# Retention norm: one product each for mean and variance, after a sum on VectorE

## The chip, the cores and the metric

The kernel runs on one core of a Trainium2 chip. The metric is the device time of one execution in microseconds (us). The engines are named as in the profile: PE is TensorE's matrix products and PEld its weight loads, DVE is VectorE, ACT is ScalarE, POOL is GpSimd, SP is SyncE (here a queue of weight loads).

## What is computed

One layer of a decoder trunk, for 16 meta tokens, 256 prompt tokens and 8 single-token samples: a mixer (a convolution branch and a retention branch) and a mixture of 16 experts behind it. The change lies in the retention branch. It has four heads, each with 512 value features, and the output of each head is normalised over its features, token by token:

```
o, S_new = _retention(qh, kh, vh, S0.astype(jnp.float32), n_lead)
omu = jnp.mean(o, -1, keepdims=True)
ovar = jnp.mean(jnp.square(o - omu), -1, keepdims=True)
on = ((o - omu) * lax.rsqrt(ovar + EPS)).reshape(B, T, D_V) * ret_gn_g.astype(jnp.float32)
y_b = (on * jax.nn.silu(g_ret.astype(jnp.float32))).astype(h.dtype) @ w_ret_out
```

## The kernel before

Everything is kept with features on the 128 partitions and tokens along the row. There are 280 tokens (T), of which the last 264 are wanted (the slice `OUT`). A head's 512 features are four tiles of 128: `oT[:, 4 * h + et, OUT]` with `et` from 0 to 3.

Each engine has one instruction stream, written out by hand, and waits for the others by counting semaphores. All streams of the mixer walk the same list of units, `UNITS`: one unit is 128 output features of one of the mixer's weight matrices. For each unit ACT rounds the weights to a high half (`w_hi`, L702), DVE makes the low half as the difference (`w_lo`, L1012), and PE does 24 products (three for each of eight feature tiles, L1414). ACT and DVE prepare the unit two ahead (`hi(w + 2)`, `lo(w + 2)`, first thing in a unit). The units run in the order `glu`, `q`, `k`, `v`, `gret`, `ret`, `gate_b`, `gate_a`, `cout`, `wo`; the expert stage follows.

Beside the units from the sixth `v` unit on, 22 retention steps run (`STEP0 <= w < STEP0 + STEPS`), step k with its unit; head h takes up steps 4h to about 4h + 7. Within a step, each engine first serves the unit and then the step, in this order on PE: scores and transposes (k = 4h), outputs `o` (k = 4h + 1, L1533), the new prompt state (k = 4h + 2, L1543), the samples' outputs from the states (`samp_o`, L1452), two broadcast products `vb` (L1557) by which DVE updates two sample states (`S_ring`, `S_five`, L1184), the transposed sample outputs `ot` (k = 4h + 5, L1563), the mean `gm` (k = 4h + 6, L1571) and the variance `gv` (k = 4h + 7, L1578). The last steps of one head overlap the first ones of the next. The products `vb` of step 4h need `v_two`, which DVE makes at the start of that step (L1165).

The norm of head h:

- k = 4h + 5: ACT copies the samples' part of the outputs out of `ot` (L863); `oT` is then complete.
- k = 4h + 6: PE multiplies the four tiles of `oT` with a 128 x 128 matrix of 1/512, adding up in PSUM (`gm`). After the two state updates of the step, DVE subtracts that mean from the four tiles (L1194). ACT squares them into `gsq` (L870).
- k = 4h + 7: PE does the same four products on `gsq` (`gv`). ACT takes the square root (L876, with a load of its function table ahead of it), DVE the reciprocal (L1198), and after that DVE scales the four tiles (L1202).

DVE's order within a step is: `w_lo` of the unit two ahead; later on `on_lo` (L1077) and, in `gret` units, the gating (L1101); `v_two` and the masked scores (k = 4h); the state updates; the norm; then four steps of the convolution (`conv_steps`, L1048), which fill the stream at a fixed quota for each unit. PSUM has seven banks for rotating use: a product that opens a tile waits until the tile seven before it is read.

Of the kernel before, what the change touches and what calls it, by code (L numbers as in the profile page):

```python
# [23 lines left out]
OUT = slice(NMETA, T)  # L24
# [284 lines left out]
def build(nc, A, W, L, H2, YD, C, C2, O):  # L309
    f32, f32r = mybir.dt.float32, mybir.dt.float32r  # L310
    ALU, ACT, AX = mybir.AluOpType, mybir.ActivationFunctionType, mybir.AxisListType

    ctx = ExitStack()
    with ctx:
# [3 lines left out]
        def sem(name):  # L318
            return ctx.enter_context(nc.semaphore(name))
# [12 lines left out]
        rstd = sb("rstd", [128, T])  # L332
# [84 lines left out]
        oT, stT, yb, ga = R2["oT"], R2["stT"], R2["yb"], R2["ga"]  # L417
# [3 lines left out]
        qk, gsq, rot, S_five = R6["qk"], R6["gsq"], R7["rot"], R7["S_five"]  # L421
# [4 lines left out]
        def cst(name):  # L426
            at, k = CON[name]
            return con[:, at:at + k]
# [31 lines left out]
        qk_ready, qm_ready, oc_ready, osq_ready, std_ready = (sem(n) for n in ("qk_ready", "qm_ready", "oc_ready", "osq_ready", "std_ready"))  # L460
        y_ready, yhi_ready, ylo_ready = sem("y_ready"), sem("yhi_ready"), sem("ylo_ready")
        m_ready, mhi_ready, mlo_ready = sem("m_ready"), sem("mhi_ready"), sem("mlo_ready")
        cc_ready, csq_ready, cz_ready, chi_ready, clo_ready, csig_ready = (sem(n) for n in ("cc_ready", "csq_ready", "cz_ready", "chi_ready", "clo_ready", "csig_ready"))
        conv_step, osb_ready, rot_ready, x2_ready = sem("conv_step"), sem("osb_ready"), sem("rot_ready"), sem("x2_ready")
        ex_ready, d_ready, member_ready, pos_ready = (sem(n) for n in ("ex_ready", "d_ready", "member_ready", "pos_ready"))
        ssq_ready, std2_ready, wrg_ready, h2_ready, A_ready = (sem(n) for n in (
# [22 lines left out]
        def seen(e, name):  # L489

            e.wait_ge(tile_ready, TILE[name][0] + 1)

        def evacuated(e, name):

            _, f, k = TILE[name]
            e.wait_ge(act_freed if f == "A" else dve_freed, k)
# [498 lines left out]
        def _(dve):  # L995
# [76 lines left out]
            for w in range(NMIX):  # L1072
# [5 lines left out]
                if w > FIRST["cout"] and w <= FIRST["cout"] + 8:  # L1078
                    f = w - 1 - FIRST["cout"]
                    dve.wait_ge(mhi_ready, f + 1)  # L1080
                    dve.tensor_tensor(m_lo[:, f, OUT], yb[:, f, OUT], m_hi[:, f, OUT].bitcast(f32), ALU.subtract).then_inc(mlo_ready, 1)
                if s in ("q", "k") and i % 2 == 1:

                    p = (0 if s == "q" else 4) + i // 2
# [28 lines left out]
                if s == "wo":  # L1113
# [6 lines left out]
                    if i == 4:  # L1120
# [5 lines left out]
                        b = bank(("lg", 0))  # L1126
# [7 lines left out]
                if w in (6, 7):  # L1134
# [3 lines left out]
                    for f in range(4 * (w - 6), 4 * (w - 6) + 4):  # L1138
# [6 lines left out]
                                      axis=AX.X, op=ALU.add))  # L1145
# [13 lines left out]
                    last.then_inc(qm_ready, 1)  # L1159
                if STEP0 <= w < STEP0 + STEPS:  # L1160
                    k = w - STEP0
                    if k < 16 and k % 4 == 0:
                        h = k // 4
                        dve.wait_ge(vhi_ready, h + 1)
                        dve.tensor_tensor(v_two[32:56, h % 2, :], v_tok[0:24, 2, h * DV:(h + 1) * DV], v_two[0:24, h % 2, :].bitcast(f32),  # L1165
                                          ALU.subtract).then_inc(vlo_ready, 1)
                    if k < 16 and k % 4 == 0:
                        h = k // 4
                        seen(dve, ("score", h))
                        b = bank(("score", h))  # L1170
                        dve.tensor_tensor(P[:, NMETA:272], b[:, NMETA:272], mask[:, h, NMETA:272], ALU.mult)
                        dve.tensor_tensor(P[:, 272:416], b[:, 272:416], mask[:, h, 0:144], ALU.mult)
                        free(dve.tensor_tensor(P[0:16, 416:432], b[0:16, 416:432], mask[0:16, h, 0:16], ALU.mult))
                    if k < 16:

                        h = k // 4
                        for j in range(2):
                            smp = 2 * (k % 4) + j
                            dve.wait_ge(S_scaled, 2 * k + j + 1)
                            seen(dve, ("vb", k, j))  # L1180
                            for dt in range(2):
                                st = state(2 * k + j)[:, dt, :]
                                f = 2 * h + dt
                                ins = dve.scalar_tensor_tensor(out=st, in0=bank(("vb", k, j))[:, :],  # L1184
                                                               scalar=kT[:, f, TP + smp:TP + smp + 1], in1=st,
                                                               op0=ALU.mult, op1=ALU.add)
                            free(ins)
                    if k >= 6 and (k - 6) % 4 == 0 and k <= 18:
                        h = (k - 6) // 4
                        seen(dve, ("gm", h))  # L1190
                        evacuated(dve, ("ot", h))
                        mb = bank(("gm", h))[:, OUT].rearrange("p (a t) -> p a t", a=1).broadcast_to([128, 4, N])
                        v = oT[:, 4 * h:4 * h + 4, OUT]
                        free(dve.tensor_tensor(v, v, mb, ALU.subtract))  # L1194
                    if k >= 7 and (k - 7) % 4 == 0 and k <= 19:
                        h = (k - 7) // 4
                        evacuated(dve, ("gv", h))
                        link(dve.reciprocal(rstd[:, OUT], rstd[:, OUT]))  # L1198
                        rb = rstd[:, OUT].rearrange("p (a t) -> p a t", a=1).broadcast_to([128, 4, N])
                        v = oT[:, 4 * h:4 * h + 4, OUT]  # L1200
                        dve.wait_ge(osq_ready, h + 1)
                        dve.tensor_tensor(v, v, rb, ALU.mult).then_inc(std_ready, 1)  # L1202
                        dve.wait_ge(std_ready, h + 1)
# [27 lines left out]
            b = bank(("lg", 1))  # L1231
# [46 lines left out]
            b = bank(("pos",))  # L1278
            psrc = b[:, 0:3 * NE].rearrange("p (t e) -> p t e", t=3)
            for c in range(2):  # L1280
                dve.tensor_tensor(prod[:, c, 0:2, :], psrc[:, 0:2, :], o12[:, c, 0:2, :], ALU.mult)
                ins = dve.tensor_tensor(prod[0:8, c, 2, :], psrc[0:8, 2, :], o12[0:8, c, 2, :], ALU.mult)
# [110 lines left out]
        def _(pe):  # L1393
# [11 lines left out]
            def done(ins):  # L1405
                ins.then_inc(tile_ready, 1)
# [12 lines left out]
            for f in range(KT):  # L1419
                b = opened(("xt", f))  # L1420
                for tt, (t0, nt) in enumerate(TOKENS):
                    pe.wait_ge(xs_ready, tt + 1)
                    ins = pe.transpose(b[:, t0:t0 + nt], xs_tok[0:nt, tt, f * 128:(f + 1) * 128], ident[0:nt, 0:nt])
# [32 lines left out]
            for w in range(NMIX):  # L1456
# [42 lines left out]
                if STEP0 <= w < STEP0 + STEPS:  # L1499
# [65 lines left out]
                        done(ins)  # L1565
                    if k >= 6 and (k - 6) % 4 == 0 and k <= 18:
                        h = (k - 6) // 4
                        evacuated(pe, ("ot", h))
                        b = opened(("gm", h))
                        for et in range(4):  # L1570
                            ins = pe.matmul(b[:, OUT], cst("mean_v"), oT[:, 4 * h + et, OUT], start=et == 0, stop=et == 3)  # L1571
                        done(ins)
                    if k >= 7 and (k - 7) % 4 == 0 and k <= 19:
                        h = (k - 7) // 4
                        pe.wait_ge(osq_ready, h + 1)
                        b = opened(("gv", h))
                        for et in range(4):
                            ins = pe.matmul(b[:, OUT], cst("mean_v"), gsq[:, et, OUT], start=et == 0, stop=et == 3)  # L1578
                        done(ins)
                    if k in (20, 21):  # L1580
                        q = k - 20
                        evacuated(pe, ("m", FIRST["q"] - 1))
# [149 lines left out]
```

## Time and profile before

| what | value |
| --- | --- |
| time, median of 3 runs | 849.36 us (848.87 to 849.75) |
| the profiled execution: its own time, its span | 851.0 us, 849.1 us |
| busy: PE, DVE, ACT | 768.2, 654.7, 503.2 us |
| mean granted clock of PE | 0.961 of full speed |

The span goes from the first to the last instruction of the profiled execution. The busy times of the engines overlap each other. The chain of work that ended last is followed back from the end: at each step to what released an instruction, or to the one before it on its engine. Granted clock is the part of PE's full speed (2.4 GHz) that it was given; the other level is half of that.

### The profile page before, as it was taken

Reading aid. Unit: us, or ns where it says so; the run is one execution under the profiler, and the core shown is the slowest. Engines: PE = TensorE matmul, PEld = TensorE weight load, DVE = VectorE, ACT = ScalarE, POOL = GpSimd, SP = SyncE. Lnnn points to the kernel's source line nnn. Section 1 sums busy time; section 2 is a strip of 40 time slices with the busy share of each in tenths; the row PEclk is TensorE's granted clock in tenths of the full one; section 3 lists DMA queues with packets and bytes.
Section 4 is the critical chain, followed back from the end, with each engine's and each line's share of the span. In section 5 each row is a group of like instructions: output and inputs, shape, how many; then the busy total and the mean of one; then the engine's idle time right before and its main releaser. Section 6 shows DMA issues by size and latency. Waiting matters only on the chain.

```text
span 849.1 us, 11991 instructions
## 1 busy us (share of the span) xinstructions
PE 768.2 (90%) x4718; PEld 664.8 (78%) x4718; DVE 654.7 (77%) x863; ACT 503.2 (59%) x628; POOL 97.4 (11%) x117
## 2 busy tenths in 40 slices
PE   3989999999998998799999894799999999999980
PEld 2989999676766687799989884688888888888860
DVE  4498999576767699796557576499899898998845
ACT  6334446465756565335485352478887878788742
POOL 0100000243332300000001000111111111110100
PEclk9999999999998999899999996699999999999995
DMA  8845454699886734355346544499999999999924
GB/s 310 304 188 200 153 192 171 210 318 300 286 278 227 256 140 146 110 198 195 105 149 211 221 149 178 160 325 368 377 383 364 369 354 371 362 369 349 364 86 165
DMA packets 38852, 211.46 MB, mean 249 GB/s; under 512 B 7502, under 2 KB 7758, under 8 KB 18924
## 3 DMA queue, kind: packets, MB, share of 16 engines
q1 hardware_dynamic: 23268, 165.39, 52.9%
q0 software_dynamic: 15088, 43.91, 15.1%
q10 hardware_dynamic: 432, 1.31, 0.4%
q8 instruction: 40, 0.66, 0.3%
q14 instruction: 24, 0.20, 0.1%
HBM read 193.45 MB, written 30.53 MB: 264 GB/s over the span
## 4 chain that ended last, share of the span: by engine, by line
PE 76%; DVE 14%; ACT 3%; DMA 3%; issue 2%; POOL 0%; SPq 0%; POOLq 0%; DVEq 0%; ACTq 0%
PE bank L1642 31%; PE bank L1414 31%; DVE w_lo L1012 3%; DVE conv L1048 3%; PE bank L1543 3%; PE bank L1533 2%; PE bank L1632 2%; DVE S_ring L1184 1%; PE bank L1452 1%; PE bank L1557 1%; DVE rstd L1198 1%; ACT w_hi L702 1%; PE bank L1664 1%; DMA x_tok<-tokens 1%; DMA S_ring<-in_state_ret 1%
## 5 line engine op out<-in xcount | busy, mean ns | idle before, releaser
L1414 PE MATMUL bank<-h_hi,w_hi 128*128 128x264 f32 (+1 forms) x640 | 191.3, 299 | 11.5 <-DVE w_lo L1012 8.9
L1414 PE MATMUL bank<-h_lo,w_hi 128*128 128x264 f32 (+1 forms) x640 | 186.4, 291 | 0.0
L1414 PE MATMUL bank<-h_hi,w_lo 128*128 128x264 f32 (+1 forms) x640 | 186.3, 291 | 0.0
L1017 DVE TENSOR_TENSOR ring_lo<-raw,ring_hi 128x2048 fp32r<-128x2048 f32 x72 | 164.2, 2289 | 26.8 <-ACT ring_hi L709 26.6
L1012 DVE TENSOR_TENSOR w_lo<-raw,w_hi 128x1024 fp32r<-128x1024 f32 x112 | 136.7, 1221 | 50.9 <-ACT w_hi L702 50.8
L702 ACT ACTIVATE w_hi<-raw 128x1024 fp32r<-128x1024 f32 x112 | 117.8, 1052 | 75.9 <-PE bank L1414 75.6
L709 ACT ACTIVATE ring_hi<-raw 128x2048 fp32r<-128x2048 f32 x72 | 138.2, 1920 | 22.4 <-PE bank L1642 22.4
L1414 PEld LDWEIGHTS bank<-h_hi,w_hi 128*128 128x128 f32 x640 | 123.0, 192 | 18.0 <-DVE w_lo L1012 11.3
L1414 PEld LDWEIGHTS bank<-h_lo,w_hi 128*128 128x128 f32 x640 | 123.0, 192 | 0.3
L1414 PEld LDWEIGHTS bank<-h_hi,w_lo 128*128 128x128 f32 x640 | 122.7, 192 | 0.0
L1048 DVE SCALAR_TENSOR_TENSOR conv<-u,vec,conv 128x256 f32<-128x256 f32 x240 | 100.9, 478 | 0.2
L1642 PE MATMUL bank<-ring_hi,x_hi 128*128 128x512 f32 x192 | 77.0, 401 | 1.4 <-DVE x_lo L1320 1.4
L1642 PE MATMUL bank<-ring_hi,x_lo 128*128 128x512 f32 x192 | 76.1, 396 | 0.0
L1642 PE MATMUL bank<-ring_lo,x_hi 128*128 128x512 f32 x192 | 76.0, 396 | 0.0
L1184 DVE SCALAR_TENSOR_TENSOR S_ring<-bank,kT,S_ring 128x512 f32<-128x512 f32 x52 | 35.7, 744 | 32.7 <-PE bank L1557 32.7
L1017 DVE TENSOR_TENSOR w_lo<-raw,w_hi 128x2048 fp32r<-128x2048 f32 x24 | 55.0, 2290 | 7.5 <-ACT w_hi L709 7.2
L709 ACT ACTIVATE w_hi<-raw 128x2048 fp32r<-128x2048 f32 x24 | 46.1, 1919 | 9.5 <-PE bank L1642 5.1
L665 POOL DMA_INDIRECT y_rows<-Y,idx x16 | 23.6, 1473 | 182.0 <-ACT Y L979 182.0
L1642 PEld LDWEIGHTS bank<-ring_hi,x_hi 128*128 128x128 f32 x192 | 36.7, 191 | 9.5 <-DVE x_lo L1320 1.8
L1642 PEld LDWEIGHTS bank<-ring_lo,x_hi 128*128 128x128 f32 x192 | 36.8, 191 | 8.1
L1642 PEld LDWEIGHTS bank<-ring_hi,x_lo 128*128 128x128 f32 x192 | 36.8, 192 | 7.7
L1414 PE MATMUL bank<-on_hi,w_hi 128*128 128x264 f32 x128 | 37.6, 294 | 4.7 <-DVE w_lo L1012 4.7
(253 smaller groups left out, 1441.7 us busy)
## 6 DMA issues: line engine op xcount, KB each, us to landing
raw<-weights SPq DMA_DIRECT2D x152, 1024.0 KB, 7.0
S_ring<-in_state_ret POOLq DMA_DIRECT2D x26, 512.0 KB, 6.1
out_ret_sample<-S_ring POOLq DMA_DIRECT2D x26, 512.0 KB, 6.3
S_five<-in_state_ret POOLq DMA_DIRECT2D x6, 512.0 KB, 5.7
out_ret_sample<-S_five POOLq DMA_DIRECT2D x6, 512.0 KB, 4.8
out_ret_prompt<-S_out POOLq DMA_DIRECT2D x8, 256.0 KB, 5.4
yy<-y_rows SPq DMA_DIRECT2D x2, 1024.0 KB, 5.9
xT<-tokens_t POOLq DMA_DIRECT2D x1, 1056.0 KB, 19.3
```

The source lines that it names most:

```text
L665: pool.indirect_dma_start(YD, bass.IndirectOffsetOnAxis(ap=idx[:, NE + e:NE + e + 1], axis=0), Y[:, e % 2, :], None, bounds_check=2 * N - ...
L702: act.activation(part_view(w_hi, w), raw_view(w), ACT.Copy).then_inc(hi_ready, 1)
L709: act.activation(ring_view(ring_hi, k), raw[raw_slot(c)][:, :].rearrange("p (k n) -> p k n", k=4), ACT.Copy).then_inc(chunk_hi, 1)
L1012: dve.tensor_tensor(part_view(w_lo, w), raw_view(w), part_view(w_hi, w).bitcast(f32), ALU.subtract).then_inc(lo_ready, 1)
L1017: dve.tensor_tensor(ring_view(ring_lo, k), raw[raw_slot(NCM + k)][:, :].rearrange("p (k n) -> p k n", k=4), ring_view(ring_hi, k).bitcast( ...
L1048: dve.scalar_tensor_tensor(out=out, in0=src, scalar=w_t, in1=out, op0=ALU.mult, op1=ALU.add).then_inc(conv_step, 1)
L1184: ins = dve.scalar_tensor_tensor(out=st, in0=bank(("vb", k, j))[:, :], scalar=kT[:, f, TP + smp:TP + smp + 1], in1=st, op0=ALU.mult, op1=A ...
L1414: ins = pe.matmul(out, a[:, k, cols], b[:, k0 + k, :], start=first and k == 0 and j == 0, stop=last and k == ks - 1 and j == 2)
L1533: ins = pe.matmul(b[:, f0:TP], v_tok[0:nt, tt, e0:e0 + 128], P[0:nt, col + f0 - t0:col + TP - t0], start=tt == 0, stop=tt == 2)
L1543: ins = pe.matmul(b[:, :], k_tok[0:nt, tt, dt * 128:(dt + 1) * 128], v_tok[0:nt, tt, h * DV:(h + 1) * DV], start=tt == 0, stop=tt == 2)
L1632: ins = pe.transpose(b[:, f * 128:(f + 1) * 128], xg[:, e % 2, at_f:at_f + 128], ident)
L1642: ins = pe.matmul(out, a[:, kk, :], b[:, kk, :], start=first and kk == 0 and j == 0, stop=last and kk == 3 and j == 2)
```

## The change

DVE now adds up a head's four feature tiles itself, into one tile of 128 x 264, and PE multiplies that one tile by the matrix of 1/512. This is done for the mean (from `oT` into the first tile of `gsq`, ahead of the state updates of step 4h + 6) and for the variance (from `gsq` into `rstd`, ahead of the state updates of step 4h + 7). Each sum is one reduction that reads the four tiles of a token one after another, that is with a stride of one row of 280 tokens. A new semaphore, `osum_ready`, lets PE wait for the sums. The first sum waits for ACT's copy of `ot`, and, from the second head on, for the last reader of `gsq`; the second waits for ACT's squares.

```diff
--- before.py
+++ after.py
@@ the DVE stream, at the start of the retention step
                     k = w - STEP0
+                    if k >= 6 and (k - 6) % 4 == 0 and k <= 18:
+                        h = (k - 6) // 4
+                        evacuated(dve, ("ot", h))
+                        if h >= 1:
+                            seen(dve, ("gv", h - 1))
+                            dve.wait_ge(osq_ready, h)
+                        dve.tensor_reduce(out=gsq[:, 0, OUT], in_=oT[:, 4 * h:4 * h + 4, OUT].rearrange("p f t -> p t f"), axis=AX.X,
+                                          op=ALU.add).then_inc(osum_ready, 1)
+                    if k >= 7 and (k - 7) % 4 == 0 and k <= 19:
+                        h = (k - 7) // 4
+                        dve.wait_ge(osq_ready, h + 1)
+                        dve.tensor_reduce(out=rstd[:, OUT], in_=gsq[:, :, OUT].rearrange("p f t -> p t f"), axis=AX.X,
+                                          op=ALU.add).then_inc(osum_ready, 1)
                     if k < 16 and k % 4 == 0:
@@ the PE stream
                     if k >= 6 and (k - 6) % 4 == 0 and k <= 18:
                         h = (k - 6) // 4
-                        evacuated(pe, ("ot", h))
+                        pe.wait_ge(osum_ready, 2 * h + 1)
                         b = opened(("gm", h))
-                        for et in range(4):
-                            ins = pe.matmul(b[:, OUT], cst("mean_v"), oT[:, 4 * h + et, OUT], start=et == 0, stop=et == 3)
-                        done(ins)
+                        done(pe.matmul(b[:, OUT], cst("mean_v"), gsq[:, 0, OUT], start=True, stop=True))
                     if k >= 7 and (k - 7) % 4 == 0 and k <= 19:
                         h = (k - 7) // 4
-                        pe.wait_ge(osq_ready, h + 1)
+                        pe.wait_ge(osum_ready, 2 * h + 2)
                         b = opened(("gv", h))
-                        for et in range(4):
-                            ins = pe.matmul(b[:, OUT], cst("mean_v"), gsq[:, et, OUT], start=et == 0, stop=et == 3)
-                        done(ins)
+                        done(pe.matmul(b[:, OUT], cst("mean_v"), rstd[:, OUT], start=True, stop=True))
```

## Rows read from the trace of the kernel before

**Rows 1.** The page: busy us of each engine; the chain by engine.

```profile
PE 768.2 (90%) x4718; PEld 664.8 (78%) x4718; DVE 654.7 (77%) x863; ACT 503.2 (59%) x628; POOL 97.4 (11%) x117
...
PE 76%; DVE 14%; ACT 3%; DMA 3%; issue 2%; POOL 0%; SPq 0%; POOLq 0%; DVEq 0%; ACTq 0%
```

**Rows 2.** Stretches: length, busy us of PE, PEld, DVE, ACT, POOL, clock, DMA.

```profile
303.00:322.00 19.00, 17.02 (x126) 15.95 (x125) 18.04 (x32) 12.51 (x22) 0.84 (x2) 1.00 0.38 116
322.00:344.00 22.00, 14.82 (x114) 13.82 (x112) 22.00 (x47) 9.49 (x19) 0.24 (x1) 0.96 0.41 146
344.00:414.00 70.00, 70.00 (x556) 69.90 (x557) 53.91 (x95) 29.04 (x39) 0.00 (x0) 0.96 0.52 177
```

**Rows 3.** The chain from 236 to 304 us: start, us, what.

```profile
248.34 0.95 ACT w_hi L702
...
251.44 2.72 DVE S_ring L1184 x4
...
260.56 0.69 DVE v_two L1165
...
262.57 5.15 PE bank L1414 x24
...
274.92 3.01 PE bank L1414 x24
```

**Rows 4.** DVE's timeline, heads 0 and 2: start, us, instruction, [idle before <-releaser].

```profile
202.63 2.73 DVE L1184 SCALAR_TENSOR_TENSOR S_ring<-bank,kT,S_ring 128x512 f32<-128x512 f32 x4 [5.38 <-PE bank L1557]
...
209.57 1.23 DVE L1012 TENSOR_TENSOR w_lo<-raw,w_hi 128x1024 fp32r<-128x1024 f32 x1 [1.46 <-ACT w_hi L702]
...
213.35 1.79 DVE L1198 RECIPROCAL rstd<-rstd 128x264 f32<-128x264 f32 x1
...
285.17 1.41 DVE L1184 SCALAR_TENSOR_TENSOR S_ring<-bank,kT,S_ring 128x512 f32<-128x512 f32 x2 [5.51 <-PE bank L1557]
```

**Rows 5.** PE's timeline at head 0's mean: the eight instructions, and the next unit.

```profile
202.69 2.05 PE L1571 MATMUL bank<-oT,con 128*128 128x264 f32 x8
204.38 0.49 PE L1414 MATMUL bank<-h_hi,w_hi 128*128 128x280 f32 x1
```

**Rows 6.** Three lines' instructions: ns min/median/max, first and last start, shapes.

```profile
L1144 DVE TENSOR_REDUCE csamp<-stT x2: 1153/1154/1155, 45.9 to 51.9; 128x32 f32<-128x960 f32 x2
...
L1158 DVE COPY qm<-qT x8: 168/173/176, 129.8 to 130.4; 128x8 f32<-128x8 f32 x8
...
L1304 DVE CAST most_i<-most x1: 149/149/149, 527.8 to 527.8; 128x1 int32<-128x1 f32 x1
```

**Rows 7.** PE's timeline between heads, and a stretch as in rows 2.

```profile
220.13 0.69 PE L1557 MATMUL bank<-v_two,pick 56*128 56x512 f32 x2 [1.62 <-DVE v_two L1165]
...
249.29 2.05 PE L1578 MATMUL bank<-gsq,con 128*128 128x264 f32 x8
...
261.39 1.19 PE L1557 MATMUL bank<-v_two,pick 56*128 56x512 f32 x2 [3.82 <-DVE v_two L1165]
...
260.00:264.00 4.00, 2.61 (x9) 2.00 (x10) 3.66 (x9) 3.94 (x7) 0.04 (x1) 0.53 0.85 296
```

**Rows 8.** DVE's and ACT's timelines at the norm of head 3.

```profile
308.79 1.24 DVE L1194 TENSOR_TENSOR oT<-oT,bank 128x1056 f32<-128x1056 f32 x1
...
312.13 1.23 DVE L1012 TENSOR_TENSOR w_lo<-raw,w_hi 128x1024 fp32r<-128x1024 f32 x1 [0.51 <-ACT w_hi L702]
...
313.96 0.49 DVE L1101 SCALAR_TENSOR_TENSOR oT<-oT,vec,sg 128x264 f32<-128x264 f32 x1
314.83 1.80 DVE L1198 RECIPROCAL rstd<-rstd 128x264 f32<-128x264 f32 x1 [0.38 <-ACT rstd L876]
...
310.07 1.08 ACT L870 ACTIVATE gsq<-oT 128x1056 f32<-128x1056 f32 x1 [4.15 <-DVE oT L1194]
...
313.02 1.28 ACT L876 ACT_TABLE_LOAD   x1
314.31 0.48 ACT L876 ACTIVATE rstd<-bank,con 128x264 f32<-128x264 f32 x1
```

More of the change, by code:

```diff
@@ L463, in build @@
         cc_ready, csq_ready, cz_ready, chi_ready, clo_ready, csig_ready = (sem(n) for n in ("cc_ready", "csq_ready", "cz_ready", "chi_ready", "clo_ready", "csig_ready"))
+        osum_ready = sem("osum_ready")
         conv_step, osb_ready, rot_ready, x2_ready = sem("conv_step"), sem("osb_ready"), sem("rot_ready"), sem("x2_ready")
```

## The prediction

> **What bounds the kernel now.** I read the page's totals first [rows 1]: TensorE (PE) is 90% busy and makes up 76% of the chain of work that ended last, VectorE (DVE) 77% and 14%. By that alone, less PE work and more DVE work would be a good exchange. But the change lies in one stage, the retention steps, so I read the busy time stretch by stretch next [rows 2]. From 303 to 322 us DVE is busy 18.04 of 19 us, from 322 to 344 all of the 22, while PE works 14.82 of 22. Only from 344 on is PE busy without a gap, 70.00 of 70. The end of the retention stage therefore belongs to DVE, and what DVE is late at 344 the kernel is late at its end: PE then has no idle time in which to catch up.
>
> In the earlier heads the bound changes within a head. The chain [rows 3] runs through PE up to the `vb` product of step 6 of a head, then through DVE and ScalarE (ACT): centring, square, the next weight half `w_hi`, `w_lo`, state updates, reciprocal, scaling, the next `w_lo`, `v_two`; then PE's `vb` product of the next head's first step, which waits for that `v_two`. DVE's timeline [rows 4] shows the same from the other side: it idles 5.38 us (head 0) and 5.51 us (head 2) before the state updates of step 6, but only 1.46 us before the `w_lo` of step 7, and nothing from there to the reciprocal. The mean and variance products of PE stand beside this, not in it.
>
> **The change, part by part.**
>
> *PE loses three of four products, eight times.* The eight PE instructions of one mean (four products, two instructions each) hold PE from 202.69 until the next unit starts at 204.38 [rows 5], 1.69 us; two of them hold it 0.42, so 1.27 us less per product and 10 us in all. Where it falls, it shortens nothing by itself: the mean product runs while DVE does the state updates that the centring waits behind in the same queue (202.63 to 205.28), and behind the variance product DVE still has `w_lo` and the state updates to do [rows 4]. In heads 0 to 2 I cost this gain at zero; PE only comes 1.3 us earlier to a wait.
>
> *One sum of DVE.* The trace has no reduction that reads with a stride of a whole row. Two rows bound it [rows 6]. Contiguous, 960 elements took 1.154 us (L1144); 1056 take 1154 x 1056/960 = 1.27 us. Strided, the copies of L1158 read `qT` at the row stride that `oT` has, and write with a stride too: 8 elements took 173 ns against 149 for one element (L1304), 3.4 ns an element, by which 1056 would take 0.15 + 3.6 = 3.8 us. The ends are far apart. The read pattern is that of L1158, but half of its excess may be the strided write, which the sum has not; halfway between 1.04 and 3.4 is 2.2 ns. I take two steps of 1.04 ns an element, 0.15 + 1056 x 2.08 = 2.35 us, and keep 1.27 and 3.8 for the range.
>
> The Trainium skill, "Advanced Engine Details and Errata", section "SBUF Cachelines", says that an access which goes to another 16-byte line each time pays a penalty, which two hits on a line would absorb; it gives no size. It speaks against this change, whose reduction takes its elements a row apart; by it the 1.27 us end is out, and L1158 agrees as far as eight elements can.
>
> *First sum of heads 0 to 2: hidden.* It stands in DVE's queue ahead of the state updates of step 6, and waits for ACT's copy of `ot`, a step earlier. Behind it wait the state updates, the PE products that read the states, and GpSimd's stores. It falls in the 5.38 to 5.51 us of idle time [rows 4], which covers even 3.8 us: zero. Without that cover it would cost its 2.35 us.
>
> *Second sum of heads 0 to 2: on the path.* It stands between the `w_lo` of step 7 and its state updates, where DVE does not idle [rows 4]: all of the state updates, the reciprocal and `v_two` move by 2.35 us. It adds a wait to PE too: the variance product now waits for it, and the 24 products of the next unit wait behind that one. Head 0: DVE passes `w_lo` at 210.7, the sum ends at 213.1, the product and the square root with its table load (1.28 + 0.48 [rows 8]) end at 215.8, the state updates at 215.7; the reciprocal moves from 213.35 to 215.85. PE has stood for 4.6 us.
>
> *What the stall does to TensorE's clock.* In this trace the one idle gap between two heads that was 3.82 us long was followed by a granted clock of 0.53 (the 1.2 GHz level), and the next unit took 5.15 us against 3.01 at full clock; behind the gap of 1.62 us the `vb` products took 0.69 us, behind that of 3.82 us 1.19 [rows 3, 7]. The new stalls are longer than 3.82, so I expect the low clock just behind the variance product. Head 1 before: the variance product starts at 249.29, and PE is ready for the next `vb` at 261.39 - 3.82 = 257.57, 8.3 us later [rows 7]; with two instructions for eight and one unit at the low clock that becomes 8.3 - 1.3 + 2.1 = 9.1. Head 0 so comes to its `vb` at 213.1 + 9.1 = 222.2, or up to 0.5 later since its unit has more columns and transposes behind it; the delayed `v_two` allows it at 220.13 + 2.5 = 222.6. I take 222.7, 2.6 us late. Head 1: the second sum runs from 251.44, where the state updates start now, to 253.8, and PE, ready at 248.0, waits for it 5.8 us; it is ready for `vb` at 262.9, and `v_two` allows it at 263.5, so the old gap of 3.82 us closes and with it goes the low clock *behind* it. From there 0.69 + 3.01 us end at 267.2 against 262.57 + 5.15 = 267.72 [rows 3]: 0.5 us won back.
>
> *Heads 2 and 3: DVE all the way.* From head 2's second sum on, nothing idles on DVE for longer than half a microsecond, save where the new waits make it. Up to the centring of head 3 (308.79 [rows 8]): 2.35 for head 2's second sum and 0.25 for its late square root and the `w_hi` behind it; 2.35 for head 3's first sum, which here has no idle time under it; and 0.9 for its product, which DVE now has to wait for (semaphore and two instructions at low clock): 5.85. From centring to reciprocal it took 314.83 - 308.79 = 6.04 us, DVE's own work there hidden beside ACT's. Now it is one chain: centring and square 2.35 (308.79 to 311.15), `w_hi` 0.95 [rows 3], `w_lo` and `on_lo` 1.85 (312.13 to 313.96), scaling 0.45, second sum 2.35, product 0.7, table load and root 1.8, together 10.45: 4.4 more. Heads 2 and 3: 10.3 us.
>
> *Sum:* 2.6 - 0.5 + 10.3 = 12.4 us. The profiled execution took 851.0 us around a span of 849.1, and becomes 863.4 around 861.5. It is 1.6 us above the median of the runs shown, 849.36; against that median I forecast 849.36 + 12.4 = **861.8 us**.
>
> **The rivals.**
>
> *Contiguous price.* The stride costs nothing and a sum takes 1.27 us. Head 0 then loses 1.8 (the stall is 3.5 us, the clock still falls), head 1 wins back 1.7, head 3's centring comes 3.4 late and its reciprocal 3.3 more: 6.8, 856.2 us. If the clock doesn't fall in head 0, or the old gap of head 1 survives with its low clock, it is 855.5 to 858.5. For it speaks L1144, the same operation; against it L1158.
>
> *L1158's full price.* A sum takes 3.8 us; five of them stand on the path, so 1.45 x 5 = 7.3 more: 869 us.
>
> *The other side: PE's pace decides.* If the two sums both lay under idle time of DVE, and PE's own queue were what the next head waits for, the 10 us that PE saves would come off: 839 us. It decides at one place, step 7 between `w_lo` and the state updates: DVE would have to idle there for at least as long as a sum takes. The rows show none in head 0 [rows 4]. Every `vb` row between heads shows PE waiting for DVE [rows 7], which speaks against it too.
>
> *Nothing comes of it.* The products are pulled out of a stretch where PE waits, and the second sum takes the place of waiting that ACT's root would impose anyway: within 0.2%. Against it: between state updates and reciprocal of head 0 no wait is shown [rows 4], and the reciprocal of head 3 waits only 0.38 us for the root [rows 8].
>
> **How the numbers follow.** Forecast 0.52; contiguous price 0.33; full price of L1158 0.05; slower by some other way 0.03; PE's pace 0.04; nothing 0.03. The range goes from 854.5, under the contiguous case with its spread, to 866, over the forecast with some 4 us for the clock and for a sum a little dearer than 2.35; it leaves out the full price, the other side, nothing, and the edges of the first two. This kernel's three runs lie within 0.1% of each other, so 0.2% (1.7 us) is about what can be told from no change: faster 0.04, same 0.04, slower 0.92.
>
> **What would show it.** Right: the sums at 2.3 to 2.4 us; the first one of heads 0 to 2 inside DVE's idle time before the state updates; the second directly behind `w_lo`, with PE's variance product released by it after 4 to 6 us of idling; a granted clock of about 0.5 just behind those products and none behind the `vb` of head 2's first step; head 3's reciprocal 2 + 10.4 us later than 314.83; DVE full from there to the start of the `ret` units, and that start late by the same 12 us, which stay to the end. Wrong: sums at 1.2 to 1.3 us (then 856); DVE idling between `w_lo` and the second sum, which would mean that it waits for ACT's square and costs more than its own time; or PE without idle time at the variance product, which would mean that DVE was ahead and the 10 us of PE are real.

## The result, and the profile after

The changed kernel took 862.52 us (median of 4 runs, 859.40 to 864.04) beside 849.56 for the kernel before (4 runs, 848.87 to 850.75): a ratio of 1.0118, 95% interval 1.0079 to 1.0157. It is slower by 13.0 us in this series. In a later one it took 862.80 (6 runs) beside 854.22 (23 runs): 1.0105, interval 1.0058 to 1.0151, or 8.6 us. The changed kernel came out alike; the kernel before did not, and why is told below.

The profiled execution took 864.04 us around a span of 862.2. The totals on its page and the chain by engine answer to [rows 1]:

```profile
PE 769.1 (89%) x4670; PEld 667.2 (77%) x4670; DVE 669.6 (78%) x871; ACT 503.4 (58%) x628; POOL 97.3 (11%) x117
...
PE 77%; DVE 15%; ACT 4%; issue 2%; DMA 2%; SPq 0%; POOLq 0%; DVEq 0%; ACTq 0%
```

PE has 48 instructions fewer and is yet busy 0.9 us longer: in this pair of traces the lower clock took back what the products saved. (In a second trace of before, below, PE is busy 774.2 us.) DVE has eight instructions more and 14.9 us more work.

Stretches of the changed kernel, with the columns of [rows 2]: first the norm of head 3, then up to the `ret` units, then those; the last three, of four us or less, stand at the variance products of heads 0 and 1 and behind the `vb` of step 12.

```profile
306.00:334.00 28.00, 21.19 (x133) 20.25 (x132) 24.37 (x38) 14.70 (x25) 0.00 (x0) 0.82 0.24 80
334.00:357.00 23.00, 17.29 (x133) 16.66 (x132) 23.00 (x50) 12.29 (x25) 1.07 (x2) 0.94 0.43 147
357.00:427.00 70.00, 70.00 (x555) 69.71 (x555) 52.70 (x92) 28.63 (x38) 0.00 (x0) 0.97 0.51 178
214.60:218.00 3.40, 3.35 (x13) 3.14 (x14) 3.40 (x5) 2.06 (x4) 1.79 (x3) 0.54 0.75 304
256.00:260.00 4.00, 2.76 (x10) 2.56 (x11) 4.00 (x6) 2.92 (x5) 1.21 (x2) 0.50 0.56 213
264.00:268.00 4.00, 3.50 (x27) 1.83 (x26) 3.94 (x9) 3.10 (x7) 0.73 (x1) 1.00 0.76 247
```

The picture of [rows 2] is there again, later: DVE full up to the `ret` units (23.00 of 23), then PE full (70.00 of 70). In the norm of head 3, where DVE had been busy 18.04 of 19 us, it now idles 3.63 of 28, and 2.66 of these it waits for what is made of its own sums (0.81 and 1.85, below).

DVE's timeline at the norm of head 0 (columns of [rows 4]):

```profile
204.59 2.73 DVE L1198 SCALAR_TENSOR_TENSOR S_ring<-bank,kT,S_ring 128x512 f32<-128x512 f32 x4 [3.32 <-PE bank L1571]
...
211.52 1.23 DVE L1013 TENSOR_TENSOR w_lo<-raw,w_hi 128x1024 fp32r<-128x1024 f32 x1 [1.46 <-ACT w_hi L703]
212.66 1.93 DVE L1174 TENSOR_REDUCE rstd<-gsq 128x264 f32<-128x1056 f32 x1
214.52 1.40 DVE L1198 SCALAR_TENSOR_TENSOR S_five<-bank,kT,S_five 128x512 f32<-128x512 f32 x2
...
217.15 1.79 DVE L1212 RECIPROCAL rstd<-rstd 128x264 f32<-128x264 f32 x1
```

The first sum (not shown; at 199.3) has gone into the idle time before the state updates, which fell from 5.38 [rows 4] to 3.32 us. The second sum stands between `w_lo` and the state updates, with nothing idle around it, and moves all that follows by its own length.

PE's timeline at the four variance products (L1589), at the `vb` of steps 8 and 12, the first ones of heads 2 and 3 (L1571), and at the first `ret` unit:

```profile
214.65 1.25 PE L1589 MATMUL bank<-rstd,con 128*128 128x264 f32 x2 [4.25 <-DVE rstd L1174]
...
223.94 0.70 PE L1571 MATMUL bank<-v_two,pick 56*128 56x512 f32 x2 [0.41 <-DVE v_two L1179]
...
257.24 1.25 PE L1589 MATMUL bank<-rstd,con 128*128 128x264 f32 x2 [5.41 <-DVE rstd L1174]
...
266.92 0.70 PE L1571 MATMUL bank<-v_two,pick 56*128 56x512 f32 x2 [0.51 <-DVE v_two L1179]
...
298.62 1.25 PE L1589 MATMUL bank<-rstd,con 128*128 128x264 f32 x2 [5.14 <-DVE rstd L1174]
...
324.39 1.25 PE L1589 MATMUL bank<-rstd,con 128*128 128x264 f32 x2 [3.17 <-DVE rstd L1174]
...
355.30 0.56 PE L1428 MATMUL bank<-on_hi,w_hi 128*128 128x264 f32 x1 [4.69 <-DVE w_lo L1013]
```

PE waits 18 us in all for the second sums (4.25 + 5.41 + 5.14 + 3.17). The clock falls behind those waits (0.54 and 0.50 in the stretches above) and no longer behind the `vb` of step 12, where 3.82 us of idle time [rows 7] have become 0.51 and the clock is 1.00. In the chain (start, us, what) the unit behind that `vb`, 5.15 us in [rows 3], is back at:

```profile
267.62 3.10 PE bank L1428 x24
```

DVE's timeline at the norm of head 3, which answers to [rows 8]:

```profile
314.08 1.93 DVE L1169 TENSOR_REDUCE gsq<-oT 128x264 f32<-128x1056 f32 x1
316.82 1.25 DVE L1208 TENSOR_TENSOR oT<-oT,bank 128x1056 f32<-128x1056 f32 x1 [0.81 <-PE bank L1584]
...
320.18 1.23 DVE L1013 TENSOR_TENSOR w_lo<-raw,w_hi 128x1024 fp32r<-128x1024 f32 x1 [0.52 <-ACT w_hi L703]
...
322.41 1.93 DVE L1174 TENSOR_REDUCE rstd<-gsq 128x264 f32<-128x1056 f32 x1
326.19 1.80 DVE L1212 RECIPROCAL rstd<-rstd 128x264 f32<-128x264 f32 x1 [1.85 <-ACT rstd L877]
```

and ACT's beside it:

```profile
321.73 1.28 ACT L877 ACT_TABLE_LOAD   x1
325.68 0.48 ACT L877 ACTIVATE rstd<-bank,con 128x264 f32<-128x264 f32 x1 [2.67 <-PE bank L1589]
```

Both sums of head 3 are on the path, and each is followed by a wait for PE's product of it (0.81, and 1.85 with the root). The load of the function table begins ahead of the second sum and is over before that sum is.

**A ruler for the experiments.** Every trace was measured at three instructions of PE: the `vb` of step 6, where the norm of head 0 begins (202.03 us before, 203.99 after), the `vb` of step 14, where that of head 2 begins (284.57, 287.56), and the first `ret` unit (343.93, 355.30). "Heads 0 and 1" is the stretch between the first two, "heads 2 and 3" the one between the last two (whose norms they are), the "stage" both together. The three rows of the kernel before:

```profile
202.03 0.73 PE L1557 MATMUL bank<-v_two,pick 56*128 56x512 f32 x2
...
284.57 0.72 PE L1557 MATMUL bank<-v_two,pick 56*128 56x512 f32 x2
...
343.93 0.56 PE L1414 MATMUL bank<-on_hi,w_hi 128*128 128x264 f32 x1 [4.69 <-DVE w_lo L1012]
```

In the kernel before the two stretches take 82.54 + 59.36 = 141.90 us, after 83.57 + 67.74 = 151.31. Of the 13.15 us between the two spans (849.08 and 862.23), then, 9.4 lie in the stage, 2.0 ahead of it and 1.8 behind it.

### The profile page after: what moved, and what is told of

The parts are those of the page before. It is cut to its first block, busy times and chain, and to the rows that moved or that the text cites. A ratio compares the mean times of both kernels' runs of the same rounds, so it can differ in the third digit from the quotient of the medians.

```text
span 862.2 us, 11906 instructions
## 1 busy us (share of the span) xinstructions
PE 769.1 (89%) x4670; PEld 667.2 (77%) x4670; DVE 669.6 (78%) x871; ACT 503.4 (58%) x628; POOL 97.3 (11%) x117
## 4 chain that ended last, share of the span: by engine, by line
PE 77%; DVE 15%; ACT 4%; issue 2%; DMA 2%; SPq 0%; POOLq 0%; DVEq 0%; ACTq 0%
PE bank L1428 32%; PE bank L1652 31%; PE bank L1557 3%; DVE w_lo L1013 3%; DVE conv L1049 2%; PE bank L1547 2%; PE bank L1642 2%; PE bank L1466 1%; DVE S_ring L1198 1%; PE bank L1571 1%; ACT w_hi L703 1%; DVE rstd L1174 1%; PE bank L1674 1%; DMA x_tok<-tokens 1%; PE bank L1437 1%
## 5 line engine op out<-in xcount | busy, mean ns | idle before, releaser
L1428 PE MATMUL bank<-h_hi,w_hi 128*128 128x264 f32 (+1 forms) x640 | 195.6, 306 | 8.9 <-DVE w_lo L1013 6.1
L1428 PE MATMUL bank<-h_lo,w_hi 128*128 128x264 f32 (+1 forms) x640 | 190.3, 297 | 0.0
L1428 PE MATMUL bank<-h_hi,w_lo 128*128 128x264 f32 (+1 forms) x640 | 190.0, 297 | 0.0
L1428 PEld LDWEIGHTS bank<-h_hi,w_hi 128*128 128x128 f32 x640 | 127.2, 199 | 14.6 <-DVE w_lo L1013 7.7
L1428 PEld LDWEIGHTS bank<-h_lo,w_hi 128*128 128x128 f32 x640 | 127.0, 198 | 0.6
L1428 PEld LDWEIGHTS bank<-h_hi,w_lo 128*128 128x128 f32 x640 | 126.7, 198 | 0.0
```

Of the source, the lines that this page charges most:

```text
L1428: ins = pe.matmul(out, a[:, k, cols], b[:, k0 + k, :], start=first and k == 0 and j == 0, stop=last and k == ks - 1 and j == 2)
```

## The experiments

The theory was that of the prediction: DVE's path sets the stage, so each sum costs its own length wherever no idle time lies under it, and PE's saving lies in its waits. Against it stood that the reduction itself is not what costs (the new waits and the clock behind them are), and that PE sets the pace.

**Both kernels again.** No edit.

> The kernel before once more, for a second trace. In the changed kernel's trace the granted clock of TensorE also fell at 57 us and at 522 us, where the change touches nothing, and about 2.5 us were lost at each by the landmarks on both sides. If these falls come by chance, a second trace of the kernel before shows its landmarks up to the retention steps and in the router differing by up to 2.5 us from the first one, while the stretch from the vb product of step 6 (202.0 us) to the first ret unit (343.9 us) stays at 141.9 us within 0.5. If the change causes them, nothing of this moves and the whole span stays within 0.5 us of 849.1.

> The changed kernel once more, for a narrower interval and a second trace. Theory A: 862 us within 1.5; the stretch from the vb product of step 6 to the first ret unit again 151.3 us (9.4 more than before) within 0.5, and what the whole time has above or below 849.4 + 9.4 = 858.8 comes from the clock before and behind that stretch. If the falls at 57 and 522 us belong to the change, they are in this trace again at both places.

The changed kernel repeats: heads 0 and 1 in 83.62 us, heads 2 and 3 in 67.72, stage 151.34. The kernel before does not, against what was expected: heads 2 and 3 in 59.37, but heads 0 and 1 in 84.51 instead of 82.54. Its profiled run took 856.65 us, 5.65 more than the first one. Stretches of this second trace of before, the first just behind the `vb` of step 8, the second 56 us into the kernel:

```profile
222.00:226.00 4.00, 3.38 (x17) 3.07 (x18) 3.97 (x9) 3.45 (x5) 1.22 (x3) 0.79 0.83 287
56.00:62.00 6.00, 4.97 (x26) 4.97 (x27) 5.62 (x9) 0.03 (x1) 0.00 (x0) 0.72 0.27 78
```

and of the first one, at the same two places:

```profile
220.00:224.00 4.00, 3.87 (x27) 3.56 (x28) 3.99 (x9) 2.99 (x4) 1.40 (x2) 1.00 0.82 289
56.00:62.00 6.00, 5.79 (x45) 5.79 (x46) 6.00 (x13) 1.06 (x1) 0.00 (x0) 1.00 0.39 127
```

The idle gaps ahead of these stretches are the same in both (1.62 us at the `vb`; 2.59 and 2.57 us near 56 us), the clock behind them is not. Each fall costs about 2 us. So the kernel before has no single time, and 849.36 was near its lower end: in the three later series its median was 852.25 to 854.38, its runs 848.24 to 857.77. The fall near 56 us is in 11 of the 13 traces, with and without the change (the second trace of the changed kernel lacks it), and is no part of it. The stage of before stands at 141.90 or 143.88 us, so the change costs 9.4 us or 7.5 there. The dearer stage of before is the commoner one: of the four traces with 1.6 us of idle time ahead of the `vb` of step 8, three show the fall behind it, with 84.4 to 84.6 us for heads 0 and 1 (the other two of them are in the last table below). By these traces, then, 7.5 us is the more usual price, and the first trace of before, from which the prediction was made, is the exception.

**The stride taken out.** Each sum reads as many elements and writes as many, but adds four neighbouring tokens in place of four feature tiles, so that the sums are no longer those of a token's features. First sum (the second in the same way on `gsq` into `rstd`):

```diff
-dve.tensor_reduce(out=gsq[:, 0, OUT], in_=oT[:, 4 * h:4 * h + 4, OUT].rearrange("p f t -> p t f"), axis=AX.X,
+dve.tensor_reduce(out=gsq[:, 0, OUT].rearrange("p (f t) -> p f t", f=4),
+                  in_=oT[:, 4 * h:4 * h + 4, OUT].rearrange("p f (t g) -> p f t g", g=4), axis=AX.X,
```

> The changed kernel with the same reduction, 264 groups of four, 1056 elements, but over four neighbouring tokens in place of the four tiles of one token, so that it reads contiguously; the norm is therefore computed from the wrong sums, all else is the same. If the stride makes the sum dear (my step), it takes 1.25 to 1.3 us instead of 1.93, and the kernel is 3 to 4 us faster than the changed one (858 to 860 us). If short groups of four do (a fixed cost for each of the 264 results, 6.7 ns each), it stays at 1.9 us and the time at 862.5 us within 1.5.

Median 858.99 us (10 runs), 3.8 less than the changed kernel of the same series. Its two sums by line (ns min/median/max, first and last start, shapes):

```profile
L1169 DVE TENSOR_REDUCE gsq<-oT x4: 1241/1248/1255, 198.7 to 311.4; 128x264 f32<-128x1056 f32 x4
...
L1175 DVE TENSOR_REDUCE rstd<-gsq x4: 1244/1246/1246, 212.5 to 319.3; 128x264 f32<-128x1056 f32 x4
```

and those of the changed kernel:

```profile
L1169 DVE TENSOR_REDUCE gsq<-oT x4: 1929/1940/1948, 199.3 to 314.1; 128x264 f32<-128x1056 f32 x4
...
L1174 DVE TENSOR_REDUCE rstd<-gsq x4: 1929/1930/1941, 212.7 to 322.4; 128x264 f32<-128x1056 f32 x4
```

The stride alone costs 0.68 us a sum; groups of only four elements cost nothing (1.25 us against the 1.27 worked out from L1144 [rows 6]). Five sums at 0.68 are 3.4 us; the stage went from 151.34 to 147.71, 3.6 less.

**The sum by two additions.** Two tiles onto two, then one onto one, contiguous all the way (the second sum; the first one in the same way, from `oT` into `gsq`):

```diff
-dve.tensor_reduce(out=rstd[:, OUT], in_=gsq[:, :, OUT].rearrange("p f t -> p t f"), axis=AX.X,
-                  op=ALU.add).then_inc(osum_ready, 1)
+link(dve.tensor_tensor(gsq[:, 0:2, OUT], gsq[:, 0:2, OUT], gsq[:, 2:4, OUT], ALU.add))
+dve.tensor_tensor(rstd[:, OUT], gsq[:, 0, OUT], gsq[:, 1, OUT], ALU.add).then_inc(osum_ready, 1)
```

> The changed kernel with each sum made by two additions (first two tiles onto two, 528 columns, then 264 columns) in place of the strided reduction; VectorE reads whole rows. By the rows for such additions a sum should take 0.55 + 0.43 + 0.05, about 1.05 to 1.15 us instead of 1.93. Theory A (VectorE's own path, five sums on it): five times 0.8 less, so 4 us faster than the changed kernel, about 858.5 us, and 5 to 5.5 us less between the vb product of step 6 and the first ret unit if head 3's waits shrink too. Theory B (PE's stalls and the low clock behind them set the loss): the stalls stay above 3 us and the clock still falls, so within 1.5 us of the changed kernel, 861 to 864 us.

Median 857.62 us (12 runs), 5.2 less than the changed kernel, and still 1.0050 of the kernel before (1.0024 to 1.0076). DVE's timeline of this kernel at head 0:

```profile
213.68 0.70 DVE L1174 TENSOR_TENSOR gsq<-gsq 128x528 f32<-128x528 f32 x1
214.42 0.43 DVE L1175 TENSOR_TENSOR rstd<-gsq 128x264 f32<-128x264 f32 x1
214.77 1.40 DVE L1198 SCALAR_TENSOR_TENSOR S_five<-bank,kT,S_five 128x512 f32<-128x512 f32 x2
```

From the start of the sum to the state updates it is 1.09 us, against 214.52 - 212.66 = 1.86 in the changed kernel; five times the difference is 3.9, and the stage is 3.4 shorter (147.98), where 5 to 5.5 had been expected. Head 0 gains nothing: its stretch from the `vb` of step 6 to that of step 8 takes 20.05 us against 19.95, and PE does not idle at its end (why is shown below, at the variance alone). The same norm at a better price is still a loss, since five sums remain on the path.

**Each half alone.** The mean by a sum with the variance as before, and the other way round; the block of the other sum is taken out of DVE's stream and its four products are put back, with the waits that belong to them (left out here):

```diff
 only_mean: DVE without the second sum; PE's variance product again
+for et in range(4):
+    ins = pe.matmul(b[:, OUT], cst("mean_v"), gsq[:, et, OUT], start=et == 0, stop=et == 3)
 only_var: DVE without the first sum; PE's mean product again
+for et in range(4):
+    ins = pe.matmul(b[:, OUT], cst("mean_v"), oT[:, 4 * h + et, OUT], start=et == 0, stop=et == 3)
```

> Only the mean goes through one sum and one product; the variance keeps its four products. Theory A: the sums of heads 0 to 2 lie in idle time of VectorE and cost nothing; head 3's sum (1.93 us) and the product that is then waited for (0.8 us) are on the path, so 2 to 3 us slower than before, 851.5 to 852.5 us; the old gap of 3.8 us in PE and the low clock behind it stay in head 1. Theory B (PE's new stalls cost the time): PE has only one new stall, in head 3, so within 1 us of before.

> Only the variance goes through one sum and one product; the mean keeps its four products. Theory A: each of the four second sums is on the path: 1.9 in head 0, 1.9 less the 2.6 us of low clock that are won back in head 1, 1.9 in head 2, and in head 3 about 1.9 plus 2 us for the root that is no longer covered: 6 to 7.5 us slower than before, 855.5 to 857 us; with the mean alone (2 to 3 us) this adds up to the 9.4 us of the stage. Theory B: all of the loss sits here, 9 us or more, 858.5 us or above.

The mean alone: 856.73 us (12 runs), 1.0033 of the kernel before (1.0009 to 1.0057). Heads 0 and 1 take 82.31 us, as before (82.54): their first sums of 1.93 us cost nothing. Heads 2 and 3 take 63.01 instead of 59.36, 3.65 more. DVE's timeline at head 3:

```profile
310.57 1.93 DVE L1169 TENSOR_REDUCE gsq<-oT 128x264 f32<-128x1056 f32 x1
313.85 1.25 DVE L1203 TENSOR_TENSOR oT<-oT,bank 128x1056 f32<-128x1056 f32 x1 [1.34 <-PE bank L1579]
```

and PE's:

```profile
312.56 1.25 PE L1579 MATMUL bank<-gsq,con 128*128 128x264 f32 x2 [5.30 <-DVE gsq L1169]
```

That is 1.93 for the sum and 1.34 for its product, which PE, idle 5.30 us before it, took 1.25 us to make: 3.27, by which the centring also is later after the `vb` of step 14 (27.49 us against 24.22), so that the first sum of head 2 costs nothing either. The remaining 0.4 is head 3's root, for which DVE waits 0.75 us instead of 0.38. By the medians the loss is 2.4 us, and 2 to 3 had been expected.

The variance alone: 858.85 us (9 runs), 1.0046 (1.0026 to 1.0065); heads 0 and 1 in 84.32, heads 2 and 3 in 64.53, 1.8 and 5.2 more than in the first trace of before. The expectation, 6 to 7.5 us, started from that trace; by the medians the loss is 4.5 us, and against the second trace of before the stage is 5.0 longer. In head 0 more than the sum is lost. Rows of DVE and PE, then the stretch from the variance product to the `vb` of step 8, first here, then in the changed kernel (columns of [rows 2]):

```profile
223.34 0.68 DVE L1171 TENSOR_TENSOR v_two<-v_tok,v_two 24x512 fp32r<-24x512 f32 x1
...
224.86 0.72 PE L1563 MATMUL bank<-v_two,pick 56*128 56x512 f32 x2
...
214.90:224.90 10.00, 10.00 (x56) 8.40 (x56) 9.73 (x15) 5.72 (x11) 2.17 (x3) 0.72 0.76 247
214.60:223.90 9.30, 8.88 (x55) 7.20 (x55) 9.17 (x13) 6.10 (x12) 2.17 (x3) 0.83 0.73 257
```

`v_two` is ready at 224.02, but PE is busy all the time since its variance product (10.00 of 10 us), at a clock of 0.72 instead of 0.83, and begins the `vb` at 224.86: PE and not DVE is the later one here. It is so in five of the eight traces that have a second sum (the sum by two additions, the variance alone, either sum twice, and the changed kernel with less convolution; the last three are below), by 0.1 to 0.9 us; in the other three PE waits 0.24 to 0.41 us for `v_two`. So the low clock behind the new wait can add up to 0.9 us to the sum, at this one place.

The two halves add up to 3.4 + 7.0 = 10.4 us of stage against 9.4 for both, all against the first trace of before; the mean's sum is free outside head 3, the variance's is paid at every head.

**Each sum twice**, for heads 0 to 2:

```diff
+if h < 3:
+    link(dve.tensor_reduce(out=rstd[:, OUT], in_=gsq[:, :, OUT].rearrange("p f t -> p t f"), axis=AX.X, op=ALU.add))
 dve.tensor_reduce(out=rstd[:, OUT], in_=gsq[:, :, OUT].rearrange("p f t -> p t f"), axis=AX.X,
```

> The changed kernel with the first sum of heads 0 to 2 done twice (the second time for nothing). In the changed kernel's trace VectorE still idles 3.3 to 4.5 us between that sum and the state updates of step 6. Theory A (hidden): 2 us more vanish there too, so the stretch from the vb product of step 6 to the first ret unit stays at 151.3 us within 0.5, and VectorE's idle time before those state updates falls to 1.3 to 2.5 us. If VectorE's total work counts, wherever it lies, the stretch grows by 6 us.

> The changed kernel with the second sum of heads 0 to 2 done twice. Theory A (on the path): each head loses 1.95 to 2 us more, the stretch from the vb product of step 6 to the first ret unit grows from 151.3 to 157 us (156.3 to 157.7), and PE's idle time before the variance products from 4.3, 5.4 and 5.1 us to 6.3, 7.4 and 7.1. The clock is low behind these stalls in either kernel and takes nothing more. If the loss comes from the low clock and not from VectorE's time, it grows by less than 3 us.

The first sum twice: median 862.15 us (4 runs), stage 151.77 against 151.34, though DVE has 5.8 us more to do. Its timeline at head 0 shows where that went:

```profile
198.49 1.94 DVE L1170 TENSOR_REDUCE gsq<-oT 128x264 f32<-128x1056 f32 x1
200.46 1.94 DVE L1172 TENSOR_REDUCE gsq<-oT 128x264 f32<-128x1056 f32 x1
204.81 2.73 DVE L1201 SCALAR_TENSOR_TENSOR S_ring<-bank,kT,S_ring 128x512 f32<-128x512 f32 x4 [2.42 <-PE bank L1574]
```

2.42 us of the cover are left even so. The 0.4 us by which the stage did grow are two differences of the clock: 0.9 more up to the `vb` of step 8, where PE is the later one as above, and 0.5 less in head 3, whose variance product took 0.71 us and not 1.25. The second sum twice: median 869.75 us (4 runs), stage 157.69, 6.4 more. Three sums of 1.94 are 5.8. The same instruction, as often, is free at one place and paid at the other.

**Less of the convolution in DVE's stream.** If DVE sets the end of the stage, taking its filler work out of there must shorten the stage of either kernel, by up to the 0.4 us that a step of the convolution takes times the steps moved; if the new waits or PE set it, not. The steps left out are done in later units.

```diff
 before_less_conv and after_less_conv
-(STEP0 + 20, 4), (STEP0, 4)
+(STEP0 + 16, 2), (STEP0, 4)
 before_conv_later (kernel before)
-(STEP0 + 20, 4), (STEP0, 4)
+(STEP0 + 24, 4), (STEP0 + 14, 1), (STEP0, 4)
```

> The kernel before, with two convolution steps instead of four in each of the 11 units from step 16 to the last gret unit; the 22 steps follow later, in the ret and gate_b units. If VectorE sets the end of the retention stage (theory A), the first ret unit comes earlier by up to 22 x 0.4 = 9 us, until PE's own 24 products of 3.0 us a unit take over: 4 to 7 us faster than before, 842 to 845 us. If PE or ACT set it, nothing changes, 849.4 us within 1.

> The same lower quota on the changed kernel. Theory A: VectorE sets the end here too and has more to win before PE takes over: 5 to 9 us faster than the changed kernel, 853.5 to 857.5 us, and still 8 us or more behind the kernel before with the same quota, since heads 0 to 2 and the waits of head 3 keep their cost. If PE's stalls set the stage's length (theory B), less VectorE work wins less than 2 us: 861 us or more.

> The kernel before with one convolution step in place of four in each of the ten units from step 14 to 23, 30 steps that follow later. With two steps in 11 units the stretch from the vb product of step 6 to the first ret unit fell from 143.9 to 137.1 us, and VectorE was still full in its last 20 us (19.6 of 19.6). If VectorE still sets the end, up to 3 us more come off, 134 to 136 us; if PE's 24 products a unit do now, it stays at 137 within 0.7. Total 845 to 849 us on a chip where the kernel before takes 854.

| kernel | median (runs) | against before, same series | heads 0 and 1 | heads 2 and 3 |
| --- | --- | --- | --- | --- |
| before_less_conv | 848.37 (6) | 0.9909 (0.9880 to 0.9938) | 84.61 | 52.44 |
| after_less_conv | 854.62 (12) | 0.9999 (0.9979 to 1.0020) | 84.11 | 62.32 |
| before_conv_later | 844.22 (8) | 0.9901 (0.9870 to 0.9932) | 84.42 | 51.44 |

Heads 2 and 3 fall from 59.4 to 52.4 and 51.4 us in the kernel before, from 67.7 to 62.3 in the changed one: DVE's work sets their end in both. From the reciprocal of head 3 to the `ret` units the two gain alike (29.1 us become 23.7 in either). The changed kernel gains less because up to the centring of head 3 it gains nothing (29.23 us from the `vb` of step 14 to it, 29.26 with the full quota), where the kernel before gains 1.5. Rows of ACT and DVE from `after_less_conv`:

```profile
305.75 1.28 ACT L797 ACT_TABLE_LOAD   x1 [3.71 <-PE bank L1428]
...
310.82 1.23 DVE L1013 TENSOR_TENSOR w_lo<-raw,w_hi 128x1024 fp32r<-128x1024 f32 x1 [1.87 <-ACT w_hi L703]
```

DVE has less to do and waits 1.87 us for ACT's `w_hi` (0.38 at that place in the changed kernel), and ACT has waited for the unit that PE does behind head 2's variance product, at a clock of 0.53 from 300.5 to 305.6. There the new wait and its clock do set the pace, as soon as DVE is quicker. By the medians `after_less_conv` is 6.25 us behind `before_less_conv`, where 8 or more had been expected; the two stages differ by 9.4. Stretches of the last kernel, up to its first `ret` unit at 340.49:

```profile
304.00:318.00 14.00, 13.98 (x103) 13.24 (x102) 10.75 (x16) 9.60 (x16) 0.00 (x0) 1.00 0.44 154
318.00:340.00 22.00, 19.05 (x158) 18.77 (x157) 21.93 (x41) 15.74 (x31) 1.07 (x2) 1.00 0.43 151
```

PE is full up to 318, and DVE only from there on (21.93 of 22). It beats both kernels: 8.0 us under the kernel before, without any change to the norm.

## Why the prediction was right, and where it was not

The forecast of 861.8 us stands against 862.52, a loss of 12.4 against 13.0. The mechanism is the one forecast, DVE's path with the second sums and head 3's first one on it. That the totals agree so closely is luck: the forecast put all 12.4 us into the stage, where the traces show 9.4 (7.5 against the second trace of before), and nothing outside, where the first pair of traces differs by 3.7. In the later series the loss was 8.6 us.

*A reading that was too general.* The chain that the prediction gives for "a head" is that of heads 1 and 2. In head 0 of the kernel before the chain stays in PE, through the mean products (202.76, 1.98 us), up to the `vb` of step 7. It did no harm: the mean alone takes three of those four products away, and the stretch from the `vb` of step 6 to that of step 8 is 18.10 us with and without them.

*One sum: the mis-sized term.* Forecast 2.35 us, measured 1.93, between the contiguous 1.25 and the forecast. About halfway between two rows was the choice, and 8 elements of a copy with a strided write too [rows 6] were a poor witness for 1056 of a read: without the fixed 0.15, 1.93 and 1.25 us over 1056 elements are 1.69 and 1.04 ns, a stride at 1.6 times the contiguous price, not twice or 3.3 times. On five sums that is 2.1 us of the 3.0 by which the stage was over-forecast. The Trainium skill, "Advanced Engine Details and Errata", section "SBUF Cachelines", which the prediction cites, lists a performance penalty for going to a different 16-byte line at each access. The runs agree in kind, with 0.68 us a sum; that the lines are the reason, no run here shows.

*First sums of heads 0 to 2, zero:* held, also at twice their length.

*Head 0, +2.6:* measured +1.85 from the `vb` of step 6 to that of step 8 (203.99 to 223.94, against 202.03 to 220.13). It is the second sum alone. DVE was the later one at step 8 (0.41 us of PE idle for `v_two`), and PE's stretch at the low clock lay under it. The forecast had the two within 0.1 us of each other (222.6 and 222.7) and took PE's; the five traces above in which PE is the later one show how near it was.

*Head 1, -0.5:* measured -0.8 up to the `vb` of step 14 (63.62 against 64.44 us from that of step 8): +1.7 for the sum, -2.5 for the clock. The latter was forecast piece by piece: behind the `vb` of step 12 (head 3's first, which the prediction's last part calls head 2's) the unit takes 3.10 us instead of 5.15, the `vb` itself 0.70 instead of 1.19, together 2.54. Against the second trace of before, with its fall behind step 8, head 1 is -2.8.

*Heads 2 and 3, +10.3:* measured +8.4. From the `vb` of step 14 to the centring of head 3 it is +5.0 (29.26 against 24.22; forecast 5.85, of which two sums too dear by 0.42 are 0.84); from the centring to the reciprocal 9.37 us (forecast 10.45). Of that last difference the sum is 0.42, and 0.65 is a step that failed: I put product, table load and root in a row, 2.5 us, but the load ran ahead, at 321.73 (ACT's rows above), and from the end of the sum to the reciprocal it is 1.85. The product itself took 1.25 at the low clock, not 0.7. From the reciprocal to the `ret` units both kernels take 29.1 us (314.83 to 343.93, 326.19 to 355.30): what DVE is late at the reciprocal, the kernel is late at `ret`, as forecast.

*PE's 10 us:* found nowhere, as forecast. PE waits 18 us for second sums. Its busy time rose by 0.9 us against the first trace of before and fell by 5.1 against the second, and the time is longer against either.

*Outside the stage, zero:* right for the change, wrong for the pair of traces. The 2.0 us ahead of the stage are the clock's fall near 56 us, which the first trace of before lacks and its second has. Behind the stage the 13 traces take 503.3 to 507.6 us, the two of before 505.2 and 506.3, the two of after 506.9 and 507.2; whether the change has a part in that last microsecond, these runs do not tell.

*The range and the rivals:* 854.5 to 866.0 held the time. The contiguous rival named 856.2; made on the chip it took 858.99. Its gain over the changed kernel was 3.8 us and would have been 5.6 by the forecast, which had a sum 1.08 us cheaper where it was 0.68. PE's pace needed DVE to idle at step 7: it does not. That the time of the kernel before is known to 0.2% was wrong: three runs within 0.1% of each other came from a kernel whose runs spread over 1.1%.

## What to carry to other kernels

Read which engine sets the end of the stage that is edited, not of the kernel: work moved off the engine that is busiest overall onto the one that is late in that stage is paid in full where that engine has no idle time, and free where it has (in heads 0 to 2 the same 1.93 us cost nothing at step 6 and everything at step 7). Where two rows bound a price from far apart, ask which of them has the same operation and the same count, and where the filler work of the late engine stands: moving 0.4 us pieces of convolution out of the stage gained 8 us, where no form of the norm tried here gained anything.

## What the runs showed of the hardware that was not expected

- A float32 reduction whose elements lie a row of 1120 bytes apart took 1.93 us for 1056 elements, the same with neighbouring elements 1.25; two contiguous additions do the sum in 1.09 us.
- The same idle gap of PE is followed by a fall of the granted clock in one run and not in the next: behind 1.62 us it was 1.00 or 0.79 over the next 4 us, behind 2.6 us 1.00 or 0.72 over 6; behind 2.96 us (the mean alone, at the `vb` of step 8) it stayed at 1.00. Each fall moved this kernel by about 2 us.
- In the changed kernel the function table load of ACT's root ran ahead of the root's operand at all four heads: at head 3 it was over at 323.01, and the root began at 325.68. It is not so for every load: the one ahead of a gate's activation came only after ACT had idled 3.71 us for PE's product (L797, above).
